# Two late items instead of one in the sum of a mixture of experts

**Profiler page.** One profiled execution on the slowest core, in us unless ns is written; L12 is line 12 of the kernel. 1 busy time (PEld: TensorE's weight loads), 2 busy tenths in 40 slices (PEclk: granted clock), 3 DMA queues, 4 the chain that ended last, 5 costly groups with the idle time before them and its releaser, 6 DMA issues.

```text
span 753.9 us, 18759 instructions
## 1 busy us (share of the span) xinstructions
PE 687.5 (91%) x7539; PEld 422.6 (56%) x7540; DVE 304.4 (40%) x925; ACT 210.5 (28%) x546; POOL 18.2 (2%) x22
## 2 busy tenths in 40 slices
PE   6999899978998989988599999999997999998985
PEld 5888457753555555544237846856554555554541
DVE  0799842266222222222154401777348222212226
ACT  1551342052222222221042101477511222222212
POOL 0000000020000000000200000000000000000001
PEclk9999899989999999999798999999998999999999
DMA  9999330512799899999999900000109976925944
GB/s 294 360 390 387 100 138 7 203 72 59 299 352 399 291 371 379 358 358 357 327 360 387 347 1 0 2 1 1 55 2 365 396 277 217 405 103 200 406 167 166
DMA packets 87246, 176.42 MB, mean 234 GB/s; under 512 B 7824, under 2 KB 21881, under 8 KB 87209
## 3 DMA queue, kind: packets, MB, share of 16 engines
q1 hardware_dynamic: 73200, 158.41, 57.3%
q0 software_dynamic: 2528, 9.57, 3.5%
q10 hardware_dynamic: 11481, 7.94, 3.4%
HBM read 164.11 MB, written 11.80 MB: 233 GB/s over the span
## 4 chain that ended last, share of the span: by engine, by line
PE 68%; DMA 17%; DVE 6%; ACT 4%; issue 3%; ACTq 2%; POOL 1%; SPq 0%; DVEq 0%; POOLq 0%
PE ps L755 15%; DMA ring<-in_moe_w 14%; PE ps L776 8%; PE ps L546 7%; PE ps L669 4%; PE ps L909 4%; PE ps L885 4%; PE ps L976 3%; PE ps L727 3%; PE ps L641 2%; PE ps L652 2%; PE ps L738 2%; PE ps L823 2%; PE ps L579 1%; PE ps L944 1%
## 5 line engine op out<-in xcount | busy, mean ns | idle before, releaser
L755 PE MATMUL ps<-ring,work 128*32 128x256 f32 x2816 | 164.8, 386 | 20.3 <-issue 10.3
L755 PEld LDWEIGHTS ps<-ring,work 128*32 128x32 f32 x2816 | 96.3, 111 | 83.4 <-issue 33.5
L1069 ACT ACTIVATE work<-ps 128x256 f32<-128x256 f32 (+6 forms) x148 | 53.3, 374 | 227.6 <-PE ps L776 101.5
L1671 DVE TENSOR_TENSOR work<-work,ps 64x256 f32<-64x256 f32 x44 | 18.7, 424 | 197.1 <-ACT work L1188 177.4
L776 PE MATMUL ps<-ring,work 128*32 128x256 f32 x1408 | 89.9, 384 | 0.9 <-DMA ring<-in_moe_w 0.9
L1405 DVE SCALAR_TENSOR_TENSOR work<-work,wdw 128x272 f32<-128x272 f32 x150 | 65.2, 500 | 1.0
L727 PE MATMUL ps<-tok,work 128*32 128x256 f32 (+1 forms) x928 | 64.6, 385 | 0.4 <-DVE work L1655 0.4
L546 PE MATMUL ps<-xT,ring 128*128 128x272 f32 x256 | 61.9, 406 | 1.1 <-DMA ring<-in_conv_w_pw 1.1
L776 PEld LDWEIGHTS ps<-ring,work 128*32 128x32 f32 x1408 | 38.9, 109 | 36.6 <-DVE work L1673 13.0
L546 PEld LDWEIGHTS ps<-xT,ring 128*128 128x128 f32 x256 | 50.3, 197 | 12.0 <-DVE xT L1382 1.1
L1188 ACT ACTIVATE work<-ps 64x256 f32<-64x256 f32 x42 | 15.8, 376 | 94.9 <-PE ps L755 94.9
(11 more groups left out here) (273 smaller groups left out, 715.9 us busy)
## 6 DMA issues: line engine op xcount, KB each, us to landing
ring<-in_moe_w SPq DMA_DIRECT2D x120, 1024.0 KB, 12.0
ring<-in_conv_w_pw SPq DMA_DIRECT2D x12, 1024.0 KB, 12.0
ybuf<-work ACTq DMA_DIRECT2D x42, 128.0 KB
ybuf<-const POOLq DMA_DIRECT2D x2, 2560.0 KB, 10.9
ring<-in_kv_w_k SPq DMA_DIRECT2D x4, 1024.0 KB, 14.0
ring<-in_kv_w_v SPq DMA_DIRECT2D x4, 1024.0 KB, 11.5
ring<-in_attn_w_q SPq DMA_DIRECT2D x4, 1024.0 KB, 10.8
ring<-in_attn_w_o SPq DMA_DIRECT2D x4, 1024.0 KB, 10.8
```

The source lines that it names most:

```text
L755: last = pe.matmul(ps[SLOTS * q:SLOTS * (q + 1), 0, 0:256], xTg[:, k, :], w[:, k, (q % 2) * 256:(q % 2 + 1) * 256], start=(k == 0), stop=( ...
L1069: return act.activation(dst, src, ACT.Copy)
```

**Timings so far.**

- time, median of 3 runs: 753.56 us (752.69 to 754.97)
- the profiled execution: its time, its span: 755.76 us, 753.9 us
- mean granted TensorE clock: 0.969
- TensorE busy: 687.5 us, 91% of the span
- VectorE busy: 304.4 us, 40%
- ScalarE busy: 210.5 us, 28%
- GpSimd busy: 18.2 us, 2%
- chain that ended last: TensorE 68%, DMA 17%, VectorE 6%, ScalarE 4%
- weights of the experts in that chain: 14%
- HBM: 164.11 MB read, 11.80 MB written, 233 GB/s over the span

**Reference program.**

```python
def hier_moe(x2d, w_group, b_group, w_expert, b_expert, w1, w3, w2):
    ...                                  # top group, top 2 experts in it, weights `combine`
    def expert_step(acc, p):
        w1e, w3e, w2e, c = p             # 1024x512, 1024x512, 512x1024
        h = jax.nn.silu(x2d @ w1e) * (x2d @ w3e)
        return acc + c[:, None] * (h @ w2e), None
    ...
# in each layer: h = layernorm(ALPHA * h + m);  h = layernorm(ALPHA * h + hier_moe(h))
```

**Modification.** The last two items stay on chip. `y_late` and the one-hot weights have 64 rows instead of 32, and `y_late` lies in a part of `xT` (layer 0) or `tok` (layer 1). The store loop of ScalarE ends one item earlier; ScalarE copies the last but one item by four copies of 32 rows, and the last one as before, half by ScalarE and half by VectorE. GpSimd's two waits before the gathers ask for one store less in all.

```diff
@@ -49,6 +49,7 @@
 THETA = 500000.0
 
 SLOTS = 32
+LATE = 2 * SLOTS
 MAX_ITEMS = (2 * T0 + EXPERTS * (SLOTS - 1)) // SLOTS
 MIN_ITEMS = 2 * SEQ // SLOTS
 WRITTEN = MIN_ITEMS - P // SLOTS
@@ -92,7 +93,7 @@
     put("ones", np.ones((1, P)))
     put("mean_d", np.full((1, P), 1.0 / D))
     put("fold", np.tile(np.eye(ROWS), (P // ROWS, 1)))
-    put("slot", np.arange(SLOTS)[None])
+    put("slot", np.arange(LATE)[None])
     put("earlier", np.tril(np.ones((4, 4)), -1).reshape(1, 16))
 
     put("full", [list(range(0, T0, SLOTS))])
@@ -223,9 +224,13 @@
         peq = view(1248, 6, SLOTS)
         wdiag = view(2048, 4, P)
 
-        late_eq, late_pick = view(1440, 6, SLOTS), view(1952, 3, SLOTS)
-        late_pickT = view(6656, 3 * P, rows=SLOTS)
-        y_late = view(0, D, rows=SLOTS)
+        late_eq, late_pick = view(1440, 6, LATE), view(1952, 3, LATE)
+        late_pickT = view(6656, 3 * P, rows=LATE)
+
+        def y_late(l):
+
+            return xT[:, :, :].rearrange("p c t -> p (c t)")[0:LATE, 0:D] if l == 0 else tok[0:LATE, 2, :]
+
         stacked = work[0:80, 7040:7056]
 
         LATE_BANK = (4, 4)
@@ -455,7 +460,7 @@
 
 
 
-            sp.wait_ge(sem("y_late_ready"), 4)
+            sp.wait_ge(sem("y_late_ready"), 8)
             for n, (b, w) in enumerate(((KB, a["kv_w_k"]), (VB, a["kv_w_v"]), (QB, a["attn_w_q"][0]), (OB, a["attn_w_o"][0]))):
                 for half in range(2):
                     dense(b + half, w, half)
@@ -503,8 +508,8 @@
                     scale(l)
                 pool.wait_ge(sem("tab_ready"), l + 1)
                 n = pool.value_load(tab[0:1, l, EXPERTS:EXPERTS + 1], min_val=MIN_ITEMS, max_val=MAX_ITEMS)
-                pool.wait_ge(sem(f"y_stored{l}_0"), ((n + 1) >> 1) * 16)
-                pool.wait_ge(sem(f"y_stored{l}_1"), (n >> 1) * 16 + 16)
+                pool.wait_ge(sem(f"y_stored{l}_0"), (n >> 1) * 16)
+                pool.wait_ge(sem(f"y_stored{l}_1"), ((n + 1) >> 1) * 16)
                 pool.sem_inc(sem("rows_stored"), 1)
                 pool.wait_ge(sem("pos_ready"), l + 1)
                 for j in range(TILES[l]):
@@ -597,7 +602,7 @@
                 def late_rows(j, half, final):
                     rows = min(P, TOKENS[l] - j * P)
                     return pe.matmul(ps[0:rows, sum_bank(j, half), :], late_pickT[:, j * P:j * P + rows],
-                                     y_late[:, half * 512:(half + 1) * 512], start=False, stop=final)
+                                     y_late(l)[:, half * 512:(half + 1) * 512], start=False, stop=final)
 
                 def weighted_rows(j, half):
                     for c in range(2):
@@ -610,7 +615,7 @@
                 tokens(1, 0)
                 pe.wait_ge(sem("late_pick_moved"), l + 1)
                 pe.wait_ge(sem("items_over"), l + 1)
-                pe.wait_ge(sem("y_late_ready"), 4 * l + 4)
+                pe.wait_ge(sem("y_late_ready"), 8 * l + 8)
                 late_rows(0, 0, True).then_inc(sem("half_ready"), 1)
                 late_rows(0, 1, False)
                 pe.wait_ge(sem("weights_turned"), 6 if l == 0 else 10)
@@ -780,7 +785,7 @@
             def turn_late_pick(l):
                 pe.wait_ge(sem("late_pick_ready"), l + 1)
                 for j in range(TILES[l]):
-                    last = pe.matmul(ps[0:SLOTS, LATE_BANK[l], j * P:(j + 1) * P], late_pick[:, j, :], ident, start=True, stop=True)
+                    last = pe.matmul(ps[0:LATE, LATE_BANK[l], j * P:(j + 1) * P], late_pick[:, j, :], ident, start=True, stop=True)
                 last.then_inc(sem("late_pick_turned"), 1)
 
             def mixture(l):
@@ -1169,7 +1174,7 @@
                     act.sem_inc(sem(f"y_stored{l}_{buf}"), 16)
                 def move_late_pick():
                     act.wait_ge(sem("late_pick_turned"), l + 1)
-                    move(late_pickT[:, 0:TILES[l] * P], ps[0:SLOTS, LATE_BANK[l], 0:TILES[l] * P]).then_inc(sem("late_pick_moved"), 1)
+                    move(late_pickT[:, 0:TILES[l] * P], ps[0:LATE, LATE_BANK[l], 0:TILES[l] * P]).then_inc(sem("late_pick_moved"), 1)
 
                 def diagonals():
                     act.wait_ge(sem("weights_ready"), l + 1)
@@ -1196,7 +1201,7 @@
                     act.dma_start(ybuf[l][bass.ds(g * SLOTS, SLOTS), :].rearrange("s (q c) -> q s c", q=QUARTERS),
                                   ysb[:, buf, :]).then_inc(sem(f"y_stored{l}_{buf}"), 16)
 
-                m = n - 1
+                m = n - 2
                 with act.If(m & 1):
                     item(0, 1, 0)
                 with act.Fori(m & 1, m - 1, 2) as g:
@@ -1206,14 +1211,15 @@
                 if l == 1:
                     for k, name in enumerate(("post_ln_g", "post_ln_b")):
                         act.dma_start(lnrow[:, k, :], a[name][1, 1:2, :].broadcast_to([P, D])).then_inc(sem("in_lnrow"), 16)
-                act.wait_ge(sem(f"h_ready{l}"), n + 1)
-                act.activation(hs[64:128, :], ps[0:64, 0, 0:256], ACT.Silu).then_inc(sem(f"silu_ready{l}"), 1)
-                act.wait_ge(sem(f"xg_ready{l}"), n + 1)
-                act.wait_ge(sem(f"xg_turned{l}"), n)
-                move(xg, ps[:, 2, 0:256]).then_inc(sem(f"xg_moved{l}"), 1)
-                act.wait_ge(sem(f"y_ready{l}"), n + 1)
-                for q in range(2):
-                    move(y_late[:, q * 256:(q + 1) * 256], ps[SLOTS * q:SLOTS * (q + 1), 1, 0:256]).then_inc(sem("y_late_ready"), 1)
+                for i in range(2):
+                    act.wait_ge(sem(f"h_ready{l}"), n + i)
+                    act.activation(hs[64:128, :], ps[0:64, 0, 0:256], ACT.Silu).then_inc(sem(f"silu_ready{l}"), 1)
+                    act.wait_ge(sem(f"xg_ready{l}"), n + i)
+                    move(xg, ps[:, 2, 0:256]).then_inc(sem(f"xg_moved{l}"), 1)
+                    act.wait_ge(sem(f"y_ready{l}"), n + i)
+                    for q in range(QUARTERS - 2 * i):
+                        move(y_late(l)[SLOTS * i:SLOTS * (i + 1), q * 256:(q + 1) * 256],
+                             ps[SLOTS * q:SLOTS * (q + 1), 1, 0:256]).then_inc(sem("y_late_ready"), 1)
                 move_late_pick()
                 diagonals()
                 combine(l)
@@ -1626,13 +1632,13 @@
 
 
                 dve.wait_ge(sem(f"pos_next{l}"), 1)
-                step(dve.tensor_scalar(begun, table[:, EXPERTS:EXPERTS + 1], -float(SLOTS), 2.0 * SLOTS, ALU.mult, ALU.add))
+                step(dve.tensor_scalar(begun, table[:, EXPERTS:EXPERTS + 1], -float(SLOTS), 3.0 * SLOTS, ALU.mult, ALU.add))
                 step(dve.tensor_scalar(rk2, pos2, begun, None, ALU.add))
                 for c in range(2):
                     eq = late_eq[:, c * n:(c + 1) * n, :]
-                    step(dve.tensor_tensor(eq, cst("slot").unsqueeze(1).broadcast_to([P, n, SLOTS]),
-                                           rk2[:, c, :].unsqueeze(2).broadcast_to([P, n, SLOTS]), ALU.is_equal))
-                    step(dve.tensor_tensor(eq, eq, last_dim(wts[:, c, 0:n], n, SLOTS), ALU.mult))
+                    step(dve.tensor_tensor(eq, cst("slot").unsqueeze(1).broadcast_to([P, n, LATE]),
+                                           rk2[:, c, :].unsqueeze(2).broadcast_to([P, n, LATE]), ALU.is_equal))
+                    step(dve.tensor_tensor(eq, eq, last_dim(wts[:, c, 0:n], n, LATE), ALU.mult))
                 dve.tensor_tensor(late_pick[:, 0:n, :], late_eq[:, 0:n, :], late_eq[:, n:2 * n, :], ALU.add).then_inc(sem("late_pick_ready"), 1)
                 step(dve.tensor_scalar(bs2, rk2, 0.0, None, ALU.is_lt))
                 step(dve.scalar_tensor_tensor(rk2, pos2, float(SLOTS), bs2, ALU.add, ALU.mult))
@@ -1648,7 +1654,7 @@
                 eq = peq[:, 0:2 * n, :].rearrange("p (c n) s -> p c n s", c=2)
                 pos2 = pos.rearrange("p (c n) -> p c n", c=2)
                 for c in range(2):
-                    ins = dve.tensor_tensor(eq[:, c], cst("slot").unsqueeze(1).broadcast_to([P, n, SLOTS]),
+                    ins = dve.tensor_tensor(eq[:, c], cst("slot")[:, 0:SLOTS].unsqueeze(1).broadcast_to([P, n, SLOTS]),
                                             pos2[:, c, 0:n].unsqueeze(2).broadcast_to([P, n, SLOTS]), ALU.is_equal)
                 ins.then_inc(sem(f"peq_ready{l}"), 1)
                 dve.wait_ge(sem(f"peq_ready{l}"), g + 1)
@@ -1677,7 +1683,7 @@
                 dve.wait_ge(sem(f"xT_ready{l}"), n + 1)
                 dve.wait_ge(sem(f"y_ready{l}"), n + 1)
                 for q in range(2, QUARTERS):
-                    dve.tensor_copy(y_late[:, q * 256:(q + 1) * 256], ps[SLOTS * q:SLOTS * (q + 1), 1, 0:256]).then_inc(sem("y_late_ready"), 1)
+                    dve.tensor_copy(y_late(l)[SLOTS:LATE, q * 256:(q + 1) * 256], ps[SLOTS * q:SLOTS * (q + 1), 1, 0:256]).then_inc(sem("y_late_ready"), 1)
 
             def combine(l):
 
```

**Estimate beforehand.** It took the last expert's weights to bound layer 0's end, and late gathers, with TensorE's products close behind, layer 1's. 753.6 + 5.0 (layer 0) - 0.8 (layer 1) = 757.8 us, range 754.5 to 760.0.

**Outcome.** Run time went up by 0.67%.

The changed kernel takes 760.14 us (median, 759.74 to 760.92) against 753.88 us before (752.69 to 754.97): the ratio is 1.0067, with a 95% interval of 1.0045 to 1.0089. It is slower, by 0.67%.

A forecast was written before the change was run, and what follows sets the result against it.

The forecast's parts named there:

- Layer 0's collision: End of layer 0's mixture: gathers move about 11 us forward, taking memory time from the last expert's weights; 5 us lost.
- The clock: Layer 0, after the longer weights wait: a lower TensorE clock gives the high part of the range; no size given.
- the sum: Whole kernel: 753.6 us before, plus 5.0 us for layer 0, minus 0.8 us for layer 1, gives 757.8 us.
- Layer 1's gain: End of layer 1's mixture: earlier gathers remove VectorE's 1.24 us wait for gathered rows; 0.8 us saved.
- the bound: Layer 1: TensorE's products feeding the second half of the statistics could hardly be ready 0.5 us sooner.
- The price of the second late item: Second late item: its added copies lie in waits, and the wider one-hot rows cost tenths.
- its base: The time of the kernel before, from which the forecast started: 753.6 us.
- The named way to the other side: Layer 0: gathers served behind the weights, or between them without delaying the last, lose nothing; 752.8 us, not slower.

**Why the prediction was right on the cause and short on the size.**

**Main cause.** The kernel became slower, 760.14 us instead of 753.88, because layer 0's gathers, freed one item earlier, moved 11 us forward into the stretch in which the weights of the last expert were arriving. They fetch 2.23 MB; the last weights took 17.46 us to land instead of 12.16, and TensorE waited 8.54 us for them instead of 2.84. Four runs show it. With the change kept and only layer 0's gathers held until the last item's first products, the kernel took 752.01 us against 754.75 us of the kernel before. With the old kernel, its own gathers held in the same way, and 2.10 MB of unused gathers at that moment it took 761.08 us against 754.75 us. With half of those bytes it took 758.44 us. With its gathers held and none added it took 754.36 us against 754.67 us. Measured against the changed kernel with its gathers held (1.0067 and 0.9962 of the kernel before), the early gathers cost about 8 us, and the rest of the change takes some 2.9 us off, of which 0.4 lie at the end of layer 1 and most stays open.

**Layer 0's collision was foreseen, with its moment.** The prediction took the 9.7 us from the issue of the last store to the first gather, put the same delay on the store before it, and had the gathers start near 359 us; they started at 359.76. That this is so close is luck: the delay was 11.3 us, and the store was issued 1.0 us earlier in that execution (348.46 instead of 349.46). It priced their 2.2 MB at 5.6 to 6.4 us and let 5 us of it reach the last item; the last load took 5.30 us longer, and the stretch from the item before to the arrival of the weights 5.73 us longer. The Trainium skill, "DMA: Bandwidth & Descriptors", section "Issuing engines are not separate DMA queues", says that transfers started by different engines run on the same 16 DMA engines and interleave. The trace agrees: from 359 to 371 us the weights' queue fell from 94.2% to 68.8% of the engines' time, while the gathers' queue had 34.3%.

**The clock was left out of the sum.** The prediction named a lower TensorE clock after the longer wait as what would give the high part of the range, and put nothing for it in the sum. After the wait the clock was granted at 0.50 from 375 to 380 us, and the last item took 8.55 us from the arrival of its weights, at a mean granted clock of 0.69, instead of 7.68 us at 0.78: 0.87 us. It belonged in the likeliest case, since in the trace before the window from 370 to 375 us, with the end of a wait of 2.84 us in it, already had a clock of 0.74. The six traces agree: from the arrival of the last weights to the first product of the keys it was 29.07 to 29.18 us in the three kernels with waits of 1.85 to 2.84 us, and 29.99 to 30.11 us in the three with waits of 6.15 to 8.54 us.

**Layer 1's gain was half of the forecast.** The wait of 1.24 us for gathered rows did go, as predicted, and the bound was named too: TensorE's products that feed the second half of the statistics. The prediction said that these products could hardly be ready 0.5 us sooner and still counted 0.8 us, against its own bound. From the last item's products to the end the kernel took 18.71 us instead of 19.14: 0.43 us. With the change kept and layer 0's gathers held it was 18.73 us, and in the three other runs, all with one late item, 19.24, 19.31 and 19.37 us.

**The price of the second late item is nil on the path.** The prediction put the added copies into waits and gave the wider one-hot rows tenths. The four copies took 1.58 us inside a wait for weights, and from the last item's products in layer 0 to the first product of the keys both kernels take 21.44 us, with 64 rows as with 32. With layer 0's gathers held, the changed kernel has all of it and is not slower than the kernel before.

**The sum.** It gave 757.8 us, with a range up to 760.0; the median came out at 760.14, 2.3 us over the sum and just past the range. By the stages of the traces the three terms came to 5.73 us of weights, 0.87 us of clock and -0.43 us of layer 1, 6.2 us in all, where the sum had 5.0 - 0.8 = 4.2 us. Another 0.3 us is its base: it started from 753.6 us, and the kernel before measured 753.88 us beside the change. The named way to the other side, gathers that land between the weights without delaying the last ones, did not come about: each MB of added gathers delayed the last weights by 2.4 to 2.6 us.

**What to carry to other kernels.**

An earlier release of a transfer that nobody waits for was not free here. Before a wait is shortened, look at what the DMA engines do at the new moment. In this kernel their share was near 1.0 there and the stream in progress ended on the critical path, so the moved bytes were paid at about the rate at which the engines ran (389 and 409 GB/s), and some 0.9 us of lower TensorE clock after the longer wait came on top. Where two stages share the code (here layer 0, bound by weights at its end, and layer 1, where the weights have already landed), the release can be tied to the last load in the one and left early in the other: with that, the change took 752.01 us instead of losing.

**What the runs showed that was not expected.**

The change with layer 0's gathers held until the last item's first products is 0.38% (0.23% to 0.53%) faster than the kernel before, some 2.9 us, of which layer 1's shorter end explains 0.4. In its trace the last weights' load took 10.52 us, where the old kernel took 12.16 and the old kernel with the same hold 12.08; what it lacks against those two in that stretch is one store of 0.13 MB. At the 400 GB/s of the stretch that store is 0.3 us of memory time, not 1.6, and each figure is from one profiled execution. Over a longer stretch less is left of it: from the first products of the last item but one until the last weights let TensorE go on it is 22.19 us, against 22.85 us in the old kernel and 22.93 us with the hold. The last item's 6.21 us, at a granted clock of 1.00, are no gain either: the lower clock came later instead (granted at 0.50 from 395 to 400 us, where the old kernel had 0.97; the 16 products with `wr` took 3.49 us instead of 2.01), and up to the first product of the keys it is 29.18 us against 29.12. What gives the rest of the 2.9 us stays open; the hold alone (1.0003) does not.

From the issue of a store of 128 KB to the first gather that waits for it, 9.7 us passed when the DMA engines were full of weights (361.01 to 370.72), and 11.3 us in the changed kernel (348.46 to 359.76). At the end of layer 1, where the engines' share was 0.49 from 728 to 733 us, it was 4.9 us (728.38 to 733.30), 4.07 of them until the store landed, as the chain of the kernel before gives it.
